# Value products of two attentions batched by head pair, index scores by four, with units two ahead and fillers at two places

## The edit

The value products of both attentions exchange their operands: V (64 columns) is the weight, the transposed probabilities stream past, and the two heads of a pair write partitions 0 to 63 and 64 to 127 of one bank. The result comes out transposed, so that the transposes `oa` and `ob` are gone and the result goes straight into the split operand of the output projection. In the first attention a batch is one head pair over all four query tiles (eight units), in the second one head pair of one query tile (two units). The division by the row sum moves from the copy out of the bank to the probabilities, before they are transposed. Scores are made two units ahead. The index scores are issued four at a time instead of two. At the entry the first piece of weights is loaded and split in two halves, and four products of a zeroed buffer stand ahead of the first projection; two filler products stand ahead of the first transposes of gathered rows.

```diff
@@ buffers and units of the first attention
-        BESIDE_MLA = [left[i - i // NT] if i % NT or i == 0 else None for i in range(8 * NT)] + left[-1:]
+        BARE = (9, 17, 25)
+        BESIDE_MLA = [None if i in BARE else left[i - sum(b < i for b in BARE)] for i in range(33)]
         def mla_unit(i):
-            h, qt = i // NT, i % NT
+            h, qt = 2 * (i // 8) + i % 2, i % 8 // 2
...
@@ ScalarE, in attention_beside
-                    act.activation(u["o"], TP[tu % 2][:, 0:u["dv"]], ACT.Copy, scale=att_rl[:, U % 4:U % 4 + 1]
-                                   ).then_inc(tp_free[tu % 2], 1)
+                def pair_hi(i):
+                    U, tu = U0 + i, TPU[name] + i
+                    act.wait_ge(att_o, U + 1)
+                    rows = pair_rows(AT_hi, unit(i))
+                    act.activation(rows, TP[tu % 2][:, 0:rows.shape[1]], ACT.Copy).then_inc(act_hi, 1)
+                def normalised(i):
+                    u, U = unit(i), U0 + i
+                    act.wait_ge(att_r, U + 1)
+                    s = u["sb"][U % len(u["sb"])][:, 0:u["kw"]]
+                    act.activation(s, s, ACT.Copy, scale=att_rl[:, U % 4:U % 4 + 1]).then_inc(S("att_n"), 1)
...
@@ VectorE, in attention_beside
+                def pair_lo(i):
+                    u, tu = unit(i), TPU[name] + i
+                    los[0] += 1
+                    dve.wait_ge(act_hi, los[0])
+                    rows = pair_rows(AT_lo, u)
+                    dve.tensor_tensor(rows, TP[tu % 2][:, 0:rows.shape[1]], pair_rows(AT_hi, u).bitcast(F32), ALU.subtract
+                                      ).then_inc(tp_free[tu % 2], 1)
...
@@ TensorE, in attention_beside
                 def output(i):
-                    u, U, tu = unit(i), U0 + i, TPU[name] + i
-                    pe.wait_ge(att_c, U + 1)
-                    pt, nb = u["pt"][i % len(u["pt"])], u["kw"] // P
+                    U, tu = U0 + i, TPU[name] + i
+                    pe.wait_ge(att_c, pt_copies(U))
+                    nb = unit(i)["kw"] // P
                     for b in range(nb):
-                        mm = pe.matmul(TP[tu % 2][:, 0:u["dv"]], pt[:, P * b:P * b + P], u["v"][b], start=b == 0, stop=b == nb - 1)
-                    mm.then_inc(att_o, 1)
+                        for side in range(2):
+                            u = unit(i - 1 + side)
+                            pt = u["pt"][side][:, P * b:P * b + P] if batch == 2 else mla_pt(side, b)
+                            at = 0 if batch == 2 else P * b
+                            mm = pe.matmul(TP[tu % 2][64 * side:64 * side + 64, at:at + pt.shape[1]], u["v"][b], pt,
+                                           start=b == 0, stop=b == nb - 1)
+                            if batch == 8 or b == nb - 1:
+                                mm.then_inc(att_o, 1)
                 scores(0)
-                if in_pairs:
-                    scores(1)
+                scores(1)
                 for i in range(n + 1):
-                    if not in_pairs and i + 1 < n:
-                        scores(i + 1)
-                    if in_pairs and i % 2 and i + 1 < n:
-                        scores(i + 1)
-                        scores(i + 2)
+                    for ahead in ((i + 2, i + 3) if in_pairs and i % 2 == 0 else () if in_pairs else (i + 2,)):
+                        if ahead < n:
+                            scores(ahead)
+                    for tile in (tiles[i:i + 1] if i < n else tiles[n:]):
+                        if tile:
+                            project_tile(*tile)
+                    if i and i % batch == 0:
+                        output(i - 1)
                     if i < n:
-                        if tiles[i]:
-                            project_tile(*tiles[i])
                         probs_t(i)
-                    if i:
-                        output(i - 1)
@@ TensorE, entry
-            for i in range(4):
-                pe.wait_ge(S("at_lo"), 2 * i + 2)
+            pe.wait_ge(S("pool_step"), 2)
+            for _ in range(4):
+                pe.matmul(ACC[3], v_a[:, 0, 0:P], v_a[:, 0, :], start=True, stop=True)
+            for kk in range(2):
...
+                for t in range(NT):
+                    cols = slice(t * P, t * P + P)
+                    for q, (a, b) in enumerate(PASSES(AT_hi[:, kk, cols], AT_lo[:, kk, cols], first_half(whi, kk), first_half(wlo, kk))):
+                        mm = pe.matmul(ACC[t][:, 0:FIRST], a, b, start=kk == 0 and q == 0, stop=False)
+            mm.then_inc(piece_used, 1)
+            for i in range(1, 4):
+                pe.wait_ge(S("at_lo"), 2 * i + 3)
                 project_piece("cqkv0", i)
@@ TensorE, index scores
-                pe.matmul(SC[n % 2][:, 0:kw], qiT[head_rows(h), h // 2, qt * P:qt * P + P], kiT[head_rows(h), 0:kw],
+                pe.matmul(INDEX_AT[n % 4][:, 0:kw], qiT[head_rows(h), h // 2, qt * P:qt * P + P], kiT[head_rows(h), 0:kw],
                           start=True, stop=True).then_inc(S("idx_mm"), 1)
-                if n % 2:
-                    project_tile(*BESIDE_INDEX[n - 1])
-                    project_tile(*BESIDE_INDEX[n])
+                for tile in BESIDE_INDEX[n - 3:n + 1] if n % 4 == 3 else ():
+                    project_tile(*tile)
@@ TensorE, behind the second attention
-            attention_beside("dsa", dsa_unit, 32, BESIDE_DSA, in_pairs=True)
-            for t in range(NT):
...
-                for k in range(4):
-                    tr = pe.transpose(OB_AT[t][:, P * k:P * k + P], o_tokb[:, t, P * k:P * k + P], ident)
-                tr.then_inc(tp_ready, 1)
...
+            attention_beside("dsa", dsa_unit, 32, BESIDE_DSA + [("ob0", 0, 0), ("ob0", 0, 1)], 2, in_pairs=True)
@@ TensorE, gather
+            for _ in range(2):
+                pe.matmul(ACC[3], ones, cmask, start=True, stop=True)
             columns(0, 0)
```

More of the change, by code:

```diff
@@ L347, in tpu @@
             ntp[0] += n
-        for name, n in (("cq", 3), ("ckv", 2), ("qa", 8), ("ka", 8), ("mla", 32), ("oa", 4),
-                        ("qi", 4), ("ki", 1), ("qkb", 8), ("dsa", 32), ("ob", 4), ("y", 8), ("h2", 8)):
+        for name, n in (("cq", 3), ("ckv", 2), ("qa", 8), ("ka", 8), ("mla", 32),
+                        ("qi", 4), ("ki", 1), ("qkb", 8), ("dsa", 32), ("y", 8), ("h2", 8)):
             tpu(name, n)
@@ L380, in copies, with pt_copies @@
             return U if U < AU["dil"] else U - 32
+        def pt_copies(U):
+            if U < AU["dsa"]:
+                return (U + 1) // 8
+            if U < AU["mat0"]:
+                return 4 + (U + 1 - 32) // 2
+            return 20 + copies(U) + 1 - 64
         raw_in = [S(f"raw_in{i}") for i in range(RAW)]
@@ L405, in build, with mla_pt, mla_pt_of @@
         att_s_sb = [work[:, 512 * i:512 * i + 512] for i in range(4)]
-        att_pt = [work[:, 2048:2560], work[:, 2560:3072]]
-        o_tok = qk_tok.rearrange("p a b c -> p (a b c)")[:, 0:2048].rearrange("p (t c) -> p t c", t=NT)
+        near_pt = [work[:, 2048:2560], work[:, 2560:3072]]
+        far_pt = phase0 + 4096
+        def mla_pt(side, b):
+            if b == 0:
+                return near_pt[side]
+            return view(far_pt + 1024 * side + 384 * (b - 1), P * (NT - b))
+        def mla_pt_of(side, qt):
+            rest = view(far_pt + 1024 * side + P * (qt - 1), 256 * qt, qt, 256)[:, :, 0:P] if qt else None
+            return near_pt[side][:, P * qt:P * qt + P], rest
         ropetmp = work[:, 0:2048]
@@ L435, in build @@
         assert y_pos + 4096 + 3072 <= n_arena
-        s_sb2 = [work2[:, 512 * i:512 * i + 512] for i in range(2)]
+        s_sb2 = [work2[:, 512 * i:512 * i + 512] for i in (0, 1, 3)] + [view(a0 + 22528, 512)]
         pt2 = [work2[:, 2048:2560], work2[:, 2560:3072]]
@@ L493, in dsa_unit, with pair_rows @@
                         kw=kw, v=[v_tok[:, b, 64 * h:64 * h + 64] for b in range(qt + 1)],
-                        dv=64, o=o_tokb[:, qt, 64 * h:64 * h + 64], sb=s_sb2, pt=pt2)
+                        at=(8 + h // 2, qt), sb=s_sb2, pt=pt2)
+        def pair_rows(a, u):
+            k, qt = u["at"]
+            return a[:, k, :] if qt is None else a[:, k, P * qt:P * qt + P]
         top[0] = a0 + 4096
@@ L754, in build @@
         left = tiles_of("qkvb0", "qkvb1")[8:]
-        left += [("qkvb2", 0, 0), ("qkvb2", 0, 1)]
-        BESIDE_MLA = [left[i - i // NT] if i % NT or i == 0 else None for i in range(8 * NT)] + left[-1:]
+        left += tiles_of("qkvb2")[:6]
+        BARE = (9, 17, 25)
+        BESIDE_MLA = [None if i in BARE else left[i - sum(b < i for b in BARE)] for i in range(33)]
+        assert len([tile for tile in BESIDE_MLA if tile]) == len(left)
         def mem_pair(l, i):
@@ L812, in wait_read, with first_half @@
             eng.wait_ge(acc_free[b], bank_uses[CH[name]][b] + 1)
+        FIRST = chunks[0]["n"]
+        def first_half(a, k):
+            return a[:, 0, FIRST * k:FIRST * k + FIRST]
         @block.sync
@@ L824, in load @@
```

(133 more changed lines are left out.)

50 lines of the change are left out of this document (24 added, 26 removed).

## The program it belongs to

```python
# first attention ("mla"): 8 heads, 96 wide, values 64 wide, mask by chunks of 64 tokens
s = einsum('bqhd,bkhd->bhqk', qi, k) * scale
s = where(mask, s, NEG)
p = softmax(s)
o_a = einsum('bhqk,bkhd->bqhd', p, v)
y_a = einsum('bse,ed->bsd', o_a.reshape(b, s, 512), w_o_a)

# second attention ("dsa"): 8 heads, 64 wide; the index scores choose the keys
logits = einsum('bqhd,bkd->bqhk', q_idx, k_idx) * 64 ** -0.5
score = einsum('bqh,bqhk->bqk', w_idx, relu(logits))
_, sel = top_k(where(adm, score, -inf), 128)
o_b = softmax(q_b . k_b[sel]) @ v_b[sel]        # per head
y_b = einsum('bse,ed->bsd', o_b.reshape(b, s, 512), w_o_b)
```

## Where the time went without the edit

| | |
|---|---|
| time, median of 3 runs | 1885.33 us (1884.79 to 1886.27) |
| profiled execution, own time | 1886.99 us |
| its span | 1885.3 us |
| TensorE busy | 1855.7 us, 98% |
| VectorE busy | 1166.9 us, 62% |
| ScalarE busy | 1035.0 us, 55% |
| GpSimd busy | 375.8 us, 20% |
| mean granted TensorE clock | 0.997 |
| chain that ended last | TensorE 77%, VectorE 13%, DMA 6%, ScalarE 2% |

### One profiled run, no edit

How to read it: one execution, slowest core, us unless ns; L and a number is a source line. 1 busy time by engine, 2 the same in 40 slices (tenths; PEclk the granted TensorE clock), 3 DMA queues, 4 the chain that set the end, 5 groups by cost and what they waited for, 6 DMA issues and landing times.

```text
span 1885.3 us, 26866 instructions
## 1 busy us (share of the span) xinstructions
PE 1855.7 (98%) x9982; PEld 1610.8 (85%) x9982; DVE 1166.9 (62%) x2459; ACT 1035.0 (55%) x1805; POOL 375.8 (20%) x455
## 2 busy tenths in 40 slices
PE   8999999999999999999999999999999999999998
PEld 8987767788777877789999999999888888888887
DVE  3345387764899999875444554455343645868872
ACT  5654443445687888764545554555443555445441
POOL 2601232010001101132122322133020101412310
PEclk9999999999999999999999999999999999999999
DMA  5411222128699999832233223223335521222131
GB/s 207 152 46 45 68 79 68 45 93 310 236 361 365 374 364 361 318 112 68 84 89 92 81 85 87 88 86 106 100 110 171 178 68 57 78 68 79 57 112 45
DMA packets 84852, 263.59 MB, mean 140 GB/s; under 512 B 9617, under 2 KB 18593, under 8 KB 84465
## 3 DMA queue, kind: packets, MB, share of 16 engines
q1 hardware_dynamic: 75456, 227.64, 35.9%
q0 software_dynamic: 8976, 33.69, 4.7%
q10 hardware_dynamic: 288, 0.53, 0.1%
HBM read 243.44 MB, written 14.16 MB: 137 GB/s over the span
## 4 chain that ended last, share of the span: by engine, by line
PE 77%; DVE 13%; DMA 6%; ACT 2%; issue 1%; POOL 0%; SPq 0%; DVEq 0%; ACTq 0%; POOLq 0%
PE pb L2678 60%; DVE wlo L1753 7%; DMA wraw<-weights 6%; PE pb L2705 5%; PE pb L3303 2%; PE pb L2764 2%; PE pb L2777 2%; PE pb L3193 1%; ACT whi L1100 1%; PE pb L3265 1%; PE pb L2741 1%; PE pb L3206 1%; PE pb L2727 1%; DVE AT_lo L2129 1%; PE pb L3204 1%
## 5 line engine op out<-in xcount | busy, mean ns | idle before, releaser
L2678 PE MATMUL pb<-whi,AT_hi 128*128 128x512 f32 (+4 forms) x1864 | 711.3, 382 | 10.5 <-DVE wlo L1753 8.5
L2678 PE MATMUL pb<-whi,AT_lo 128*128 128x512 f32 (+4 forms) x1864 | 676.2, 363 | 0.0
L1753 DVE TENSOR_TENSOR wlo<-wraw,whi 128x1024 fp32r<-128x1024 f32 (+4 forms) x430 | 494.8, 1165 | 292.5 <-ACT whi L1100 290.4
L2678 PE MATMUL pb<-wlo,AT_hi 128*128 128x512 f32 (+4 forms) x1864 | 674.8, 362 | 0.0
L1100 ACT ACTIVATE whi<-wraw 128x1024 fp32r<-128x1024 f32 (+4 forms) x446 | 440.3, 995 | 342.3 <-PE pb L2678 293.4
L2678 PEld LDWEIGHTS pb<-whi,AT_hi 128*128 128x128 f32 x1864 | 351.9, 189 | 59.7 <-issue 25.7
L2678 PEld LDWEIGHTS pb<-whi,AT_lo 128*128 128x128 f32 x1864 | 351.2, 188 | 39.6
L2678 PEld LDWEIGHTS pb<-wlo,AT_hi 128*128 128x128 f32 x1864 | 352.4, 189 | 33.5 <-issue 2.7
L2705 PE MATMUL pb<-arena 128*128 128x128 f32 (+1 forms) x892 | 132.4, 273 | 2.8 <-DVE AT_lo L1774 0.8
L2705 PEld LDWEIGHTS pb<-arena 128*128 128x128 f32 (+1 forms) x892 | 108.7, 140 | 28.9 <-issue 8.3
L3059 PE MATMUL pb<-whi,AT_hi 128*128 128x512 f32 x256 | 105.5, 412 | 2.6 <-DVE wlo L1753 2.3
(11 more groups left out here) (364 smaller groups left out, 2627.2 us busy)
## 6 DMA issues: line engine op xcount, KB each, us to landing
wraw<-weights SPq DMA_DIRECT2D x328, 512.0 KB, 5.2
wraw<-weights SPq DMA_DIRECT2D x96, 384.0 KB, 3.1
x_mid<-arena POOLq DMA_DIRECT2D x8, 512.0 KB, 3.5
arena<-weights SPq DMA_DIRECT2D x6, 512.0 KB, 7.1
wraw<-weights SPq DMA_DIRECT2D x8, 336.0 KB, 8.2
arena<-arena SPq DMA_DIRECT2D x32, 65.0 KB, 3.3
arena<-x_t SPq DMA_DIRECT2D x4, 512.0 KB, 6.8
arena<-x SPq DMA_DIRECT2D x4, 512.0 KB, 8.9
```

What stands on the lines that cost most here:

```text
L1753: dve.tensor_tensor(w_slot(wlo, p, p % SPL), raw_slot(p), w_slot(whi, p, p % SPL).bitcast(F32), ALU.subtract).then_inc(lo_done[p % SPL], 1)
L2678: mm = pe.matmul(ACC[bank][:, 0:n], a, b, start=kc == 0 and q == 0, stop=i == c["count"] - 1 and kk == per - 1 and q == 2)
```

## Measured

The kernel needs nearly the same time, 0.44% more.

| | before | after |
|---|---|---|
| time, median of 7 runs | 1885.40 us (1884.79 to 1887.32) | 1893.67 us (1891.38 to 1897.52) |
| ratio of after to before | | 1.0044, 95% interval 1.0034 to 1.0054 |
| profiled execution, own time / span | 1886.99 / 1885.3 us | 1892.21 / 1890.5 us |
| mean granted TensorE clock | 0.997 | 0.998 |

The kernel became slower by 8.3 us, where 16 us less were forecast. The first two lines are the head of the page of after, the third its chain by engine.

The account below looks back on a forecast made before the run. The prediction took TensorE, busy for 98% of the span, to bound the kernel; -17 + 7.6 + 3 - 3.6 - 2.3 - 1 - 3 = -16.3 us gave 1869 us, range 1861 to 1878.

Parts of the forecast that it names:

- short waits in this stage: Second attention: short TensorE waits go away, 1 us saved.
- Value products: Both attentions: the two heads of a pair use different column halves and overlap, 17 us saved.
- the three waits at the units without a projection tile: First attention, units 9, 17, 25: waits for the bank the batch before holds, about 1 us each, 3 lost.
- its terms, -8.5 + 1.5 + 3 - 1.9: First attention's share: overlapping value products, four switches at 0.38 us, three bank waits, one set of 16 transposes saved.
- The two sets of transposes: Both attentions: two sets of 16 transposes go away, 1.9 us each, 3.6 saved.
- The cost of a switch: Value products of both attentions: 4 + 16 new switches between array modes at 0.38 us, 7.6 us lost.
- Index scores by four: Index scores: six switches fewer, 2.3 us saved.
- Entry: Kernel start: filler products let the clock rise before the data comes, 3 us saved.
- Gather: Transposes of gathered rows: the fillers fall into a wait and give nothing.

Follow-up runs that it names:

- the rounds in odd units: Changed kernel with the 16 selection rounds beside the second attention in odd units 1 to 21, two in each of 13 to 21: 1891.17 us, ratio 1.0025.

## Review

### Why the prediction was wrong

**The main cause.** The change was forecast to save 16 us and cost 8. Most of that gap of 24 us, 15 by the profiled executions, lies in the second attention and what follows it up to the gather: 5.3 us of saving forecast, 10.0 us of loss measured. There TensorE issues the scores of a head pair at the head of a unit (one head and one tile of 128 queries), one unit earlier than before, into the same two banks, and the second head's product has to wait until VectorE has read the bank. VectorE gets there by copy, low part, a selection round, reciprocal and maxima, about 2.8 us behind the transposes, while TensorE has only one projection tile and one set of transposes in between, 1.7 us. That wait, 0.4 to 0.8 us, came 11 times in 16 pairs, and in ten of them the two halves no longer overlapped: the score products there took 27.6 us of TensorE's timeline, 14.5 before. With the pair issued behind the projection tile of its unit, and nothing else changed, they took 14.4, the kernel took 1885.47 us, 8.7 us less, and those waits were gone. The prediction had no such term: it counted short waits in this stage as 1 us to be saved.

**The step that failed: VectorE left out.** The prediction took the kernel to be bound by TensorE alone: "where the attentions run its timeline is almost gapless, so the change is worth what it takes off that engine". A gapless TensorE does not mean that the next engine has slack; the loss in the score pairs above and the one that follows are both waits on VectorE. From the index scores to the second attention VectorE is busy for 60.5 of 75 us before; after, TensorE reached the second output projection early and stood for 4.2 us on VectorE's reading of the first, then ran 12 products at the lower level of its clock (1.2 GHz), 0.43 us apart instead of 0.23. The stretch lost 4.6 us where the index scores had gained 2.2. With 8 of the 16 selection rounds that VectorE runs beside these projections left out, and nothing else changed, the kernel took 1885.96 us, 7.7 us less. In the traces TensorE came 2.2 us earlier there, and VectorE's reading of the first output projection started 2.6 us later, 64.5 us behind the first index score for 61.9: its accumulations of the index scores had become longer (below). How much of the wait each of the two is worth was not tried apart.

**Value products.** The prediction took 17 us off for these, as the products of two heads go to different column halves and overlap. Right: a batch of the first attention takes 2.31 us where two heads in sequence would take 4.2. The first attention with the lost `oa` transposes and the three waits at the units without a projection tile (0.85 us each, 1 us forecast) gained 6.9 us; its terms, -8.5 + 1.5 + 3 - 1.9, gave 5.9. (The two sets of transposes are 3.8 us by their row, not the 3.6 of the sum.)

**The cost of a switch.** The prediction counted 0.38 us for each batch of value products, for going to half the array and back; this was too high, if anything. In the second attention, units without a selection round take 6.25 us a pair instead of 6.66, 0.41 less; half of eight products (0.84) less 0.38 was forecast, 0.46 us. All value products of both attentions took 33.7 us of TensorE's timeline before and 20.4 after, 13.3 less, where 17 less 7.6 for the switches, 9.4, were forecast. This leaves out what a switch costs ahead of a batch: there its first entry comes 0.33 us behind the last projection product, where these follow each other at 0.23. The Trainium skill, "TensorEngine Tiling (Array Packing)", Key Properties, states that a change of the tiling mode drains TensorE; the trace agrees with this 0.1 us ahead of a batch.

**Index scores by four.** The prediction took off 2.3 us for six switches fewer. TensorE's part was right: from the first index score until all scores and 22 projection tiles are out it needs 40.6 us, 42.8 before. VectorE's part was missed: its 21 accumulations there took 25.7 us instead of 17.7.

**Entry.** The prediction took off 3 us, as four filler products let the clock rise before the first data comes; wrong by 3.7 us. (By its own rows, 20 products at 0.15 us for 5.69, it is 2.6.) The clock does rise and the products are 0.15 us apart from the second on, as said, but 18 us later TensorE waits 3.2 us for ScalarE's copy of the result, which hangs on the row norms and on the load of x, both 0.7 us later than before. The first attention starts 0.7 us later too. What the fillers gain falls into that wait; it would have been seen by following the gain to the next thing that TensorE needs from another engine.

**Gather.** The prediction gave nothing for the two fillers ahead of the transposes of the gathered rows. Roughly right in sum: the lower clock behind the wait is gone (the projection products from there to the next transposes take 9.2 us for 11.0; so in five of the six traces with fillers), but TensorE has the rows 1.3 us later, 7.1 us behind the start of their transfer's issue for 5.8. Why they do was not tried.

With both losses taken away (the pair behind the tile, and the 8 rounds, which the selection needs, left out) the kernel took 1879.7 us, 6.4 us faster than before it (ratio 0.9962). What is left to the 1869 us forecast, 10.7 us, is by the traces mainly the entry (3.7 us) and waits ahead of transposes of 7.4 us in the second attention, for the bank that a pair's result still holds; no run took those away, so this part is argued and not shown.

### What to carry to other kernels

Before counting what a change takes off the busiest engine, add up the other engines in that stretch and follow the gain to the next point where the busy engine needs something from them: here 2.2 us saved on a full TensorE above a VectorE at 80% came back as a loss of 4.6. When work is issued further ahead, the buffers it goes into must come free further ahead as well; with the same two banks, count the steps on the other engine between the last use of a bank and its release against the work that the first engine has in between. If the two halves of a pair overlap only when they start together, a wait of half a microsecond on the second costs twice: here 6.7 us of waits made the pairs 13 us longer.

### What was not expected of the hardware

VectorE's accumulations of the index scores are stretched where GpSimd's subtractions (2.40 us each) run at the same time: one over 128x256 takes 0.48 us alone, and 2.45 when it starts 0.2 us behind a subtraction. In the changed kernel they lie beside subtractions for 14.2 us, before for 6.9: 21 took 25.7 us after and 17.7 before (busy us, mean ns, idle ahead), first before, then after. That issuing the scores by four is what moved them there was not tried by itself.

```profile
L2034 DVE SCALAR_TENSOR_TENSOR arena<-arena,small 128x256 f32<-128x256 f32 (+2 forms) x21 | 17.7, 843 | 9.3 <-ACT arena L1376 5.0 <-DVE arena L2020 3.6
```

```profile
L2112 DVE SCALAR_TENSOR_TENSOR arena<-arena,small 128x256 f32<-128x256 f32 (+2 forms) x21 | 25.7, 1226 | 4.8 <-ACT arena L1424 3.4 <-DVE arena L2098 0.4
```

A wait of the same length does not always cost the clock. Behind the 3.1 to 3.2 us wait at the entry the granted clock of the stretch from 20 to 30 us was 1.00 in the changed kernel's trace and in that with fewer rounds, and 0.83 to 0.90 in the other four of its kind. All of them were at the full 2.4 GHz ahead of it. In the second attention a wait of 3.40 us left the clock at 1.00 in the kernel with the pair behind the tile, and one of 3.35 us was followed by 1.2 GHz in that with the rounds in odd units. A wait much shorter can be followed by it too: in the kernel before, products stood 0.43 us apart behind a pair of scores that a wait of 1.0 us had split. This may be part of why the changed kernel's times spread over 6 us where those of before, taken with them, spread over 2.5.
